# A hybrid trunk layer on eight cores: the latent slots of the weight stream spread between wide slots, and the bias rows multiplied later

### What does this kernel compute?

```python
def hybrid_layer(x, cos, sin, norm_g, w_in, b_merge, mla_q_norm, mla_kv_norm, mla_w_uq, mla_w_ukv,
                 pool_w, pool_scale, gla_w_gate, gla_b_gate, gla_norm, w_branch, w_out):
    h = rmsnorm(x, norm_g)
    proj = h @ w_in
    (c_q, c_kv, k_rope, z_a, u_b, z_b, q_c, k_c, v_c, gate_lr, z_c, gates) = jnp.split(proj, _split_points(), axis=-1)
    y_a = mla_branch(c_q, c_kv, k_rope, mla_q_norm, mla_kv_norm, mla_w_uq, mla_w_ukv, cos, sin) * jax.nn.silu(z_a)
    y_b = pool_branch(u_b, pool_w, pool_scale) * jax.nn.silu(z_b)
    y_c = gla_branch(q_c, k_c, v_c, gate_lr, gla_w_gate, gla_b_gate, gla_norm) * jax.nn.silu(z_c)
    ys = jnp.stack([y_a, y_b, y_c], axis=2)
    p = jnp.einsum('bsnw,nwd->bsnd', ys, w_branch)
    g = jax.nn.sigmoid(gates.reshape(B, S, N_BRANCH, D) + b_merge)
    merged = jnp.sum(g * p, axis=2)
    return x + merged @ w_out
```

### What was edited?

The order of the stream is now three wide slots, a latent slot, two wide, a latent, two wide, a latent, two wide, a latent, and then the other seven wide slots with the same chain between them. The five rows are multiplied one at a time after wide slots 3 to 7, into one bank; ScalarE copies them, where VectorE did. To free that bank, the pooled projection and the linear branch's q share a bank, which is a fourth one to be zeroed.

```diff
--- before.py
+++ after.py
@@ -82,7 +82,8 @@
 
 
 
-STREAM = (_some("w", 0, 8) + _all("lat") + _some("w", 8, 11) + _all("uq") + _some("w", 11, 13) + _all("uk") + _some("w", 13, KT)
+STREAM = (_some("w", 0, 3) + _some("lat", 0, 1) + _some("w", 3, 5) + _some("lat", 1, 2) + _some("w", 5, 7) + _some("lat", 2, 3) + _some("w", 7, 9)
+          + _some("lat", 3, 4) + _some("w", 9, 12) + _all("uq") + _some("w", 12, 14) + _all("uk") + _some("w", 14, KT)
           + [s for name in ("g", "pool", "uv", "vc", "branch1", "branch0", "branch2", "out", "last") for s in _all(name)])
 AT = {slot: n for n, slot in enumerate(STREAM)}
 
@@ -303,7 +304,7 @@
 
         MERGE_ORDER = (1, 0, 2)
         LAT_BANK, KR_AT = 2, (P, P + SMALL)
-        K_BANKS, QC_BANK = (3, 6), 7
+        K_BANKS, OWN_BANK, QC_AT, ROW_BANK = (3, 6), 5, 256, 7
         ZC_BANK, GATE_BANKS = 4, (5, 6, 7)
         LINEAR_BANK = 3
         VC_BANK, YC_BANK, OUT_BANK = 0, 4, 5
@@ -361,10 +362,6 @@
                 return h_own[:, kt, :]
 
 
-            pe.wait_ge(rows_landed, 32)
-            for n in range(R_END // NCOL):
-                mm(bank[3 + n], spread_in, row_in[:, n * NCOL:(n + 1) * NCOL], start=True, stop=True).then_inc(rows_spread, 1)
-
             pe.wait_ge(x_landed[0], 16)
             pe.wait_ge(x_landed[1], 16)
             pe.wait_ge(diag_done, TB)
@@ -379,7 +376,6 @@
 
 
             pe.wait_ge(band_done, 1)
-            pe.wait_ge(rows_copied, R_END // NCOL)
             for q in range(4):
                 for n in range(4):
                     kt = 4 * q + n
@@ -390,7 +386,7 @@
             pe.wait_ge(poolT_done, 4)
             pe.wait_ge(ones_set, 1)
             pe.wait_ge(zero_set, 1)
-            for b in (*K_BANKS, LAT_BANK):
+            for b in (*K_BANKS, LAT_BANK, OWN_BANK):
                 mm(bank[b], ones[0:1, 0:P], zero_row, start=True, stop=False)
 
             def gates_and_pool(kt, w):
@@ -401,13 +397,13 @@
                     mm(bank[4][group(j), :].rearrange("p (s n) -> p s n", s=2), h_own[:, kt, :], w_z[:, 0:3:2, j * 256:(j + 1) * 256],
                        start=first, stop=end)
                 for j in range(G4):
-                    mm(bank[5][group(j), 0:256], poolT[:, kt, group(j)], w_z[:, 1, j * 256:(j + 1) * 256], start=first, stop=end)
+                    mm(bank[OWN_BANK][group(j), 0:256], poolT[:, kt, group(j)], w_z[:, 1, j * 256:(j + 1) * 256], start=False, stop=False)
 
             def linear_qk(kt, w):
 
-                first, end = kt == 0, kt == KT - 1
+                end = kt == KT - 1
                 for h in range(G_HEADS):
-                    mm(bank[QC_BANK][group(h), 0:G_DK], h_own[:, kt, :], w[:, W_Q + h * G_DK:W_Q + (h + 1) * G_DK], start=first, stop=end)
+                    mm(bank[OWN_BANK][group(h), QC_AT:QC_AT + G_DK], h_own[:, kt, :], w[:, W_Q + h * G_DK:W_Q + (h + 1) * G_DK], start=False, stop=end)
                 for h in range(G_HEADS):
                     last = mm(bank[K_BANKS[h // 2]][:, h % 2 * SEQ:(h % 2 + 1) * SEQ], w[:, W_K + h * G_DK:W_K + (h + 1) * G_DK], hT[:, kt, :],
                               start=False, stop=end and h % 2 == 1)
@@ -420,21 +416,44 @@
                     gates_and_pool(kt, w)
                     linear_qk(kt, w)
 
-            wide(0, 8)
+            def latents(k):
+
+                w_lat = slot("lat", k)
+                for kt in range(4 * k, 4 * k + 4):
+                    first, end = kt == 0, kt == KT - 1
+                    w = w_lat[:, kt % 4]
+                    for tb in range(TB):
+                        tokens = hT[:, kt, tb * P:(tb + 1) * P]
+                        mm(bank[tb], tokens, w[:, LORA:2 * LORA], start=first, stop=end)
+                        mm(bank[LAT_BANK][:, KR_AT[tb]:KR_AT[tb] + SMALL], tokens, small[:, kt, :], start=False, stop=False)
+                    for j in range(G4):
+                        last = mm(bank[LAT_BANK][group(j), 0:P], h_own[:, kt, :], w[:, j * P:(j + 1) * P], start=False, stop=end)
+                last.then_inc(slot_used, 1)
+
+            def spread_rows(n):
+
+                if n:
+                    pe.wait_ge(rows_copied, n)
+                mm(bank[ROW_BANK], spread_in, row_in[:, n * NCOL:(n + 1) * NCOL], start=True, stop=True).then_inc(rows_spread, 1)
+
+            wide(0, 3)
             pe.wait_ge(small_landed, 16)
-            for kt in range(KT):
-                first, end = kt == 0, kt == KT - 1
-                if kt % 4 == 0:
-                    w_lat = slot("lat", kt // 4)
-                w = w_lat[:, kt % 4]
-                for tb in range(TB):
-                    tokens = hT[:, kt, tb * P:(tb + 1) * P]
-                    mm(bank[tb], tokens, w[:, LORA:2 * LORA], start=first, stop=end)
-                    mm(bank[LAT_BANK][:, KR_AT[tb]:KR_AT[tb] + SMALL], tokens, small[:, kt, :], start=False, stop=False)
-                for j in range(G4):
-                    last = mm(bank[LAT_BANK][group(j), 0:P], h_own[:, kt, :], w[:, j * P:(j + 1) * P], start=False, stop=end)
-                if kt % 4 == 3:
-                    last.then_inc(slot_used, 1)
+            latents(0)
+            wide(3, 4)
+            pe.wait_ge(rows_landed, 32)
+            spread_rows(0)
+            wide(4, 5)
+            spread_rows(1)
+            latents(1)
+            wide(5, 6)
+            spread_rows(2)
+            wide(6, 7)
+            spread_rows(3)
+            latents(2)
+            wide(7, 8)
+            spread_rows(4)
+            wide(8, 9)
+            latents(3)
 
             def turn(dst, src, ready, at, done):
 
@@ -457,7 +476,7 @@
                     last.then_inc(slot_used, 1)
 
 
-            wide(8, 9)
+            wide(9, 10)
             pe.wait_ge(const_landed, 16)
             pe.wait_ge(c_done, 2)
             for n in range(2):
@@ -471,7 +490,7 @@
             pe.wait_ge(token_sum_done, 1)
             mm(bank[2][:, 256:257], token_sum, ssq_q, start=True, stop=True).then_inc(q_summed, 1)
 
-            wide(9, 10)
+            wide(10, 11)
             pe.wait_ge(ckvT_done, 2)
             pe.wait_ge(k_rope_done, 2)
             for tb in range(TB):
@@ -484,12 +503,12 @@
                 last = nc.tensor.transpose(bank[2][0:G_RANK, tb * P:(tb + 1) * P], lr_tok[:, tb, :], ident)
             last.then_inc(lr_turned, 1)
 
-            wide(10, 11)
+            wide(11, 12)
             pe.wait_ge(cqT_done, 1)
             pe.wait_ge(krT_done, 1)
             project("uq", bank[0], 2 * QW, lambda kt, j: cqT[:, kt, :])
 
-            wide(11, 12)
+            wide(12, 13)
             pe.wait_ge(lrT_done, 1)
             pe.wait_ge(q_rope_done, 2)
             for m in range(2):
@@ -498,7 +517,7 @@
                 last = mm(bank[1][0:ROPE, (2 + m) * P:(3 + m) * P], q_rope[:, m].rearrange("p s f -> p (s f)"), ident, start=True, stop=True)
             last.then_inc(q_turned, 1)
 
-            wide(12, 13)
+            wide(13, 14)
             pe.wait_ge(qT_done, 2)
             w = slot("uk", 0)
             for m in range(2):
@@ -506,14 +525,14 @@
                     last = mm(bank[m][group(j), :], qnT[:, m, group(j)], w[:, 2 * j + m, :], start=True, stop=True)
             last.then_inc(slot_used, 1)
 
-            wide(13, 14)
+            wide(14, 15)
             for m in range(2):
                 pe.wait_ge((q_lat_low, q_lat_high)[m], 1)
                 for kt in range(LT):
                     last = nc.tensor.transpose(bank[(2, 0)[m]][:, kt * P:(kt + 1) * P], q_lat[:, m, kt * P:(kt + 1) * P], ident)
                 last.then_inc(q_lat_turned, 1)
 
-            wide(14, KT)
+            wide(15, KT)
             pe.wait_ge(q_latT_low, 1)
             pe.wait_ge(q_latT_high, 1)
             pe.wait_ge(mask_landed, 16)
@@ -535,6 +554,7 @@
             pe.wait_ge(pooled_done, 1)
             pe.wait_ge(k_copied, 2)
             pe.wait_ge(qc_done, 1)
+            pe.wait_ge(rows_copied, R_END // NCOL)
             gates_and_zc(0, 1)
             for n in range(2):
                 last = nc.tensor.transpose(bank[LINEAR_BANK][:, n * P:(n + 1) * P], pooled[:, n * P:(n + 1) * P], ident)
@@ -696,6 +716,9 @@
                 for n in range(2):
                     kt = 2 * a + n
                     fn(hT[:, kt, :], bank[a % 3][:, n * SEQ:(n + 1) * SEQ], ACT.Copy, scale=g_norm[:, kt:kt + 1]).then_inc(hT_even, 1)
+            for n in range(R_END // NCOL):
+                act.wait_ge(rows_spread, n + 1)
+                fn(row_all[:, n * NCOL:(n + 1) * NCOL], bank[ROW_BANK], ACT.Copy).then_inc(rows_copied, 1)
             act.wait_ge(angle_done, 2)
             fn(trig.rearrange("p c n -> p (c n)"), trig.rearrange("p c n -> p (c n)"), ACT.Sin).then_inc(trig_done, 1)
             act.wait_ge(slot_used, used("lat"))
@@ -724,8 +747,8 @@
             act.wait_ge(slot_used, used("w"))
             fn(za, bank[4][:, 0:256], ACT.Silu).then_inc(za_done, 1)
             fn(zb, bank[4][:, 256:512], ACT.Silu).then_inc(zb_silu, 1)
```

(7 more changed lines are left out.)

### What does the profiler show before the change?

How to read it: one execution, slowest core, us unless ns; L and a number is a source line. 1 busy time by engine, 2 the same in 40 slices (tenths; PEclk the granted TensorE clock), 3 DMA queues, 4 the chain that set the end, 5 groups by cost and what they waited for, 6 DMA issues and landing times.

```text
span 504.3 us, 4851 instructions; the slowest of 8 cores (495.9 to 504.3 us)
## 1 busy us (share of the span) xinstructions
PE 331.7 (66%) x2226; PEld 141.7 (28%) x2226; DVE 43.3 (9%) x94; ACT 34.3 (7%) x65; POOL 31.0 (6%) x79
## 2 busy tenths in 40 slices
PE   0799986999986857266466567446564455657454
PEld 0394643555643423021122222112220011101000
DVE  0340000000200110004100000001000000101000
ACT  2130000000100310002400000001000000000000
POOL 0587000000100000000000000000000000000000
PEclk9997997999997997866777878776755675656657
DMA  8994999995899999999999999999999999999993
GB/s 228 346 340 160 317 307 326 344 340 221 291 318 322 355 340 347 341 350 345 339 340 346 348 342 348 338 334 339 326 326 340 343 346 346 350 344 347 344 374 129
DMA packets 15447, 162.99 MB, mean 323 GB/s; under 512 B 1577, under 2 KB 2990, under 8 KB 8254
## 3 DMA queue, kind: packets, MB, share of 16 engines
q1 hardware_dynamic: 14800, 162.27, 94.2%
q10 hardware_dynamic: 626, 0.40, 0.3%
HBM read 162.41 MB, written 0.26 MB: 323 GB/s over the span
## 4 chain that ended last, share of the span: by engine, by line
DMA 47%; PE 26%; issue 24%; DVE 0%; ACT 0%; POOL 0%; ACTq 0%; POOLq 0%
DMA ring<-w_in_dram 41%; PE bank L432 7%; DMA ring<-mla_w_uv_dram 4%; PE bank L412 3%; PE bank L456 3%; DMA head_mem<-spread_dram 2%; PE bank L376 2%; PE bank L366 2%; PE bank L401 2%; PE bank L433 1%; PE bank L435 1%; PE bank L452 1%; PE bank L352 1%; PE bank L394 1%; PE bank L404 1%
## 5 line engine op out<-in xcount | busy, mean ns | idle before, releaser
L456 PE MATMUL bank<-ring,h_own 128*32 128x512 f32 x384 | 68.2, 867 | 0.0
L452 PE MATMUL bank<-ring,h_own 128*32 128x256 f32 x128 | 16.0, 589 | 70.9 <-DMA ring<-w_in_dram 70.9
L432 PE MATMUL bank<-ring,h_all 128*128 128x512 f32 x64 | 37.0, 661 | 4.0 <-DMA ring<-w_in_dram 4.0
L412 PE MATMUL bank<-h_all,ring 128*128 128x256 f32 x128 | 33.8, 409 | 0.0
L658 PE MATMUL bank<-ring,h_all 128*32 128x512 f32 x112 | 20.7, 886 | 14.5 <-DMA ring<-w_out_dram 13.9
L456 PEld LDWEIGHTS bank<-ring,h_own 128*32 128x32 f32 x384 | 17.3, 159 | 42.5 <-issue 42.0
L412 PEld LDWEIGHTS bank<-h_all,ring 128*128 128x128 f32 x128 | 24.4, 201 | 6.5 <-issue 3.5
L452 PEld LDWEIGHTS bank<-ring,h_own 128*32 128x32 f32 x128 | 3.1, 134 | 79.8 <-DMA ring<-w_in_dram 77.6
L401 PE MATMUL bank<-ring,h_own 128*32 128x512 f32 x128 | 18.7, 660 | 7.9 <-DMA ring<-w_in_dram 7.9
L352 PE MATMUL bank<-ring,ybT 128*32 128x512 f32 x64 | 12.7, 933 | 13.5 <-DMA ring<-w_branch_dram 13.5
L352 PE MATMUL bank<-ring,yaT 128*32 128x512 f32 x64 | 13.7, 1001 | 10.5 <-DMA ring<-w_branch_dram 10.5
(11 more groups left out here) (192 smaller groups left out, 238.5 us busy)
## 6 DMA issues: line engine op xcount, KB each, us to landing
ring<-w_in_dram SPq DMA_DIRECT2D x16, 3584.0 KB, 27.4
ring<-w_in_dram SPq DMA_DIRECT2D x20, 2048.0 KB, 21.3
ring<-w_branch_dram SPq DMA_DIRECT2D x12, 2048.0 KB, 27.3
ring<-w_out_dram SPq DMA_DIRECT2D x7, 2048.0 KB, 26.5
ring<-w_in_dram SPq DMA_DIRECT2D x8, 1024.0 KB, 20.4
ring<-mla_w_uq_dram SPq DMA_DIRECT2D x4, 768.0 KB, 7.8
x_tok<-x_dram SPq DMA_DIRECT2D x2, 1024.0 KB, 10.0
ring<-mla_w_ukT_dram SPq DMA_DIRECT2D x1, 2048.0 KB, 12.8
```

The source lines that it names most:

```text
L412: last = mm(bank[K_BANKS[h // 2]][:, h % 2 * SEQ:(h % 2 + 1) * SEQ], w[:, W_K + h * G_DK:W_K + (h + 1) * G_DK], hT[:, kt, :], start=False, ...
L432: mm(bank[tb], tokens, w[:, LORA:2 * LORA], start=first, stop=end)
L452: mm(bank[ZC_BANK][group(j), 0:256], h_own[:, kt, :], w[:, j * 256:(j + 1) * 256], start=first, stop=end)
L456: last = mm(bank[GATE_BANKS[n]][group(j), :], h_own[:, kt, :], w[:, at:at + NCOL], start=first, stop=end)
```

### How fast was the old version?

| | before |
|---|---|
| time, median of 3 runs | 505.25 us (504.74 to 516.84) |
| the profiled execution: its time | 506.13 us |
| its span, slowest core (core 6) | 504.3 us |
| spans of all cores | 495.9 to 504.3 us |
| busy: TensorE / VectorE / ScalarE / GpSimd | 66% / 9% / 7% / 6% of the span |
| DMA queue of the stream | 162.27 MB, 94.2% of 16 engines' span |
| chain that ended last | DMA 47%, TensorE 26%, issue 24% |

### Did it help?

Change in run time: -1.6%.

The changed kernel takes 498.31 us (median of 5 runs, 496.75 to 511.80), the kernel before 505.86 us beside it. The ratio is 0.9844, 95% interval 0.9812 to 0.9875: about 1.6% faster, 7.9 us by the ratio. The whole interval lies between no change and 2%.

The account below looks back on a forecast made before the run. The weight stream was taken to bound the kernel, through its stops at a full ring. 6 us from the start and 3.6 us from the latent slots made 9.6, less 1 for shared memory: 8.6 us, 496.6 us, range 492 to 501.

Parts of the forecast that it names:

- What bounds the kernel: Whole kernel: the weight stream bounds it, so what counts is how long the stream stands still because the ring is full.
- the first stop: Stream standing still in 40 to 50 us, until the first wide slot is used up: 6.6 us lost.
- the second stop: Stream standing still in 120 to 140 us, as the fourth latent slot is not free before 124.75 us: 7.4 us lost.
- The start: Before the first wide slot: transposition some 7.4 us earlier without the row copies, less 1.3 us zeroing; 6 us regained.
- Two small terms of the step: Zeroing a fourth bank at the start gives back 1.3 us; row multiplications between wide slots, some 4 us, are covered.
- The latent block: Latent slots spread between wide ones: fourth done near 118 us, 3.8 of 7.4 us still lost, 3.6 us gained.
- The 1 us off for the shared memory: Cores share memory, so others partly make up a stopped core's loss by a faster stream: 1 us taken off the gain.
- the sum: Gains from both stops together: 9.6 us, before 1 us was taken off.
- the first term: Gain at the start, before the first wide slot is free: 6 us of the stream regained.
- The other side: Latent slots spread early hold the ring before a lead is built: 508 us; slower by over 2% had chance 0.03.

### Why was the prediction right, and where not?

Forecast was 496.6 us in a range of 492 to 501, with "within 2%" as the likeliest; the kernel took 498.31 us where the kernel before took 505.86 (ratio 0.9844, 0.9812 to 0.9875).

**What bounds the kernel: right, and the main cause.** The kernel reads 163 MB of weights through a ring, and where the ring is full the stream stops. The change is faster because it took both stops away: averaged over the cores they went from 4.5 and 5.2 us to 0.2 and 0.5 us, 9.0 us together, and the cores were done 8.1 us earlier in the mean. Behind 140 us the stream ran at the same rate in both, 344 GB/s against 343 between 140 and 320 us. That it is the stops was shown by taking each away alone. With the rows moved alone the first stop vanished and the second stayed, and the kernel took 501.69 us; with the latent slots spread alone it was the other way round, and 499.85 us (506.81 us for the kernel before beside both). With the old order, but half of the latent products left out, the second stop vanished too, and the time was 500.36 us. In the mean of the cores these four kernels won 3.0, 5.6, 5.4 and, both changes together, 8.1 us, where 3.6, 5.0, 5.2 and 9.0 us of stops had gone. How much the slowest core lies above the mean, 1.9 to 3.9 us, does not follow the stops. With half of the latent products left out of the changed kernel the mean fell by 1.0 us, about what was left of its stops, but the time by 2.7 us, to 495.59 us, and that rest is not explained.

**The start: right in its mechanism, its size twice what the mean gave.** The step said that the diagonal of the norm waits 7.4 us behind the row copies, that the first slot would be free 6 us earlier, and that all 6 us come back to the stream. The norm's roots are now followed by the diagonal after 0.1 us, and the first wide slot begins 6.9 us earlier in the mean of the cores (34.5 instead of 41.4 us) and is used up 6.5 us earlier (40.0 instead of 46.5). But with the rows moved alone the kernel gained 3.0 us in the mean of the cores and 5.1 us of time. The 6 us were read from core 6, whose first stop was 7.4 us; the mean over the cores was 4.5, and no core can regain more than it had lost. With the first stop gone the second also grew, from 5.2 to 5.9 us. Two small terms of the step were off as well: zeroing the fourth bank cost 0.9 us and not 1.3 where the clock stayed full (eight products took 3.67 us, six had taken 2.81), and the row multiplications between the slots took 5.6 us and not some 4, which cost nothing, as the stream did not stop there.

**The latent block: the mis-sized term.** The step counted that 3.8 us of the second stop's 7.4 would remain, a gain of 3.6 us. In the mean 0.5 us of 5.2 remained, and spreading alone brought 5.6 us in the mean and 7.0 us of time. TensorE was forecast well, the fourth latent slot done near 118 us: the cores had it between 113.8 and 118.9 us. But on the three cores that had it at 117.6 to 118.9 us the stream lost only 0.8 to 1.2 us and not 3.8, so the miss lies in where the stream had got to by then. One term of it can be named. The stream was put at 6.2 us per slot, while a slot of 2.1 MB takes 6.3 us at the 331 GB/s that core 0 shows between 60 and 100 us; by this estimate the stream asks for the fourth latent's room, about eleven slots on, over a microsecond later than was counted. That was worked out and not tested, and it covers only part of the some 3 us; the rest stays open.

**The 1 us off for the shared memory: not settled.** Both changes together took away 9.0 us of stops and gave 8.1 us in the mean, but the spreading alone took away 5.0 and gave 5.6; with stops known to some tenths, a discount of 1 us is neither shown nor refuted. What is shown is that most of a stop is not made up by the neighbours, and that a core can run faster while others stand still. In the windows where some cores stopped, the others moved more: core 7 had 352 GB/s between 40 and 60 us while core 6 stood still for 7.4 us, and 338 GB/s in the changed kernel, where hardly any core stops. By the Trainium skill, HBM Reference, Specifications (TRN2), the two cores of a domain share its bandwidth, and one that streams alone gets more than its share. The trace agrees, 352 against 338 GB/s, though it does not show which cores share a domain.

**Which core the sum was read from: what it left out.** Both terms were read from core 6, the slowest before. In the profiled executions that core won 13.6 us, core 0 won 3.9 us and became the slowest, and the mean of the eight won 7.8 us. The time followed the mean, as the slowest core lay 3.9 us above it before and 3.3 us after. Against what each half alone gave in the mean, the first term was 3.0 us too large and the second 2.0 us too small. The sum came out near because the two errors met; it was not right in its parts.

**The other side.** The rival was that each early latent slot makes a new stop, 508 us. No such stop appeared: the DMA share of 60 to 100 us, where two of the latent slots lie, is 1.00 or 1.01 on all eight cores, and around the first and the fourth of them, in 40 to 60 and 100 to 140 us, the stops are 0.2 and 0.5 us in the mean.

### What carries over to other kernels?

When a stream through a ring bounds the kernel, do not count the busy time of the engines but the time in which the stream stands still, and ask which slot's release ends it. Slots that the engine uses slower than they arrive (10.6 us against 6.3 here) belong between slots that it uses faster (3.57 us), and what only has to be ready late does not belong in front of the first release. On several cores, read the stops of all of them before summing: here the slowest core had the largest stops (15.0 us where the mean had 9.7), and another core took its place when they were gone.

### What was not expected of the hardware?

The same instructions in front of the first wide slot ran at different clocks on different cores, and the spread of the first stop goes with that. The zeroing products, timeline of TensorE, first the kernel before on cores 6 and 7 (where the first stop was 7.4 and 1.2 us), then the changed kernel on cores 6 and 0:

```profile
39.04 4.04 PE L394 MATMUL bank<-y_out,ones 1*128 1x512 f32 x6 [0.91 <-issue]
```

```profile
37.57 2.81 PE L394 MATMUL bank<-y_out,ones 1*128 1x512 f32 x6 [0.97 <-issue]
```

```profile
29.79 3.67 PE L390 MATMUL bank<-y_out,ones 1*128 1x512 f32 x8 [0.92 <-issue]
```

```profile
29.82 6.11 PE L390 MATMUL bank<-y_out,ones 1*128 1x512 f32 x8 [0.94 <-issue]
```

And the granted clock around them in the changed kernel, on core 6 and on core 0:

```profile
30.00:40.00 10.00, 10.00 (x60) 4.66 (x63) 0.00 (x0) 0.00 (x0) 8.32 (x21) 0.83 0.99 339
```

```profile
30.00:40.00 10.00, 10.00 (x34) 3.59 (x34) 0.00 (x0) 0.00 (x0) 8.30 (x21) 0.54 0.99 330
```

All eight cores came from the transposition and the bands at full clock and sat idle about 1 us for the last copy of the pooled channels. Then, before the change, the clock stayed at 1.00 through the zeroing on four of them (cores 0, 1, 5 and 7), and six of these products took 2.81 us; on the other four it fell in them to the lower of its two levels (0.50, 1.2 of 2.4 GHz) and they took 4.0 to 4.3 us. On cores 0, 1 and 5 it fell a little later, in the first wide slot (0.60 to 0.66 between 40 and 42 us), and only core 7 kept it. The first stop follows the time at which the first wide slot is used up: core 7 had it at 43.88 us and stopped for 1.2 us, cores 0, 1 and 5 at 44.56 to 45.43 us and stopped for 2.6 to 3.4 us, the others at 47.52 to 48.84 us and stopped for 5.2 to 7.4 us.

In the changed kernel eight products took 5.9 to 6.1 us on cores 0, 1 and 3 and 3.7 to 4.0 us on the five others, where the clock fell only at their end or in the first wide slot. In both profiled executions the cores whose zeroing was slow have the longest spans, 501.3 to 504.3 us against 495.9 to 500.8 us before and 493.2 to 496.9 us against 490.7 to 492.4 us after. So the core that sets the time is one on which the clock fell early; that it is long for this reason alone was not tested, as core 0 had only 1.0 us of stops in the two windows.

The Trainium skill, TensorE: Matmul & The Clock Gate, What's actually happening, says that the same kernel shows different numbers of slow matmuls from run to run, because what the clock gate counts by runs freely and does not begin with the kernel. That is said of a kernel's start. The trace shows something like it in mid-kernel and between the cores of one execution, 6.11 against 3.67 us for the same eight products; that the reason is the same is not shown.
